# Routing on the unnormalised tokens: the first tile's expert choice beside the last output product, and a tenth place for expert weights

## The chip, the cores and the metric

The kernel runs on one core of a Trainium2 chip. The metric is the device time of one execution in microseconds (us), median of the runs shown. A profiled execution gives the trace; its own time stands beside its span below. PE is TensorE, PEld its weight loads, DVE VectorE, ACT ScalarE, POOL GpSimd, SP SyncE.

## The reference

Two layers, each a mixer and a mixture of 32 experts (4 groups of 8), over 256 tokens of width 1024 in float32. Each token takes two experts of one group.

```python
def reference(x, attn_norm_g, w_in, ..., final_norm_g):
    for l in range(DEPTH):                       # 2 layers, 256 tokens, width 1024
        h = _rmsnorm(x, attn_norm_g[l])
        x = x + _mixer(h, w_in[l], ...)          # window attention and a gated recurrence, then merged @ w_out
        h = _rmsnorm(x, ffn_norm_g[l])
        y = _hier_moe(h.reshape(B * L, D), w_router_group[l], ..., w_expert_down[l])
        x = x + y.reshape(B, L, D).astype(x.dtype)
    return _rmsnorm(x, final_norm_g)

def _hier_moe(xf, w_rg, b_rg, w_re, b_re, w_gate, w_up, w_down):
    p_g = jax.nn.softmax((xf @ w_rg).astype(jnp.float32) + b_rg.astype(jnp.float32), axis=-1)
    p_top, g_top = lax.top_k(p_g, 1)             # one of 4 groups
    logits_e = jnp.einsum('td,gde->tge', xf, w_re).astype(jnp.float32) + b_re.astype(jnp.float32)
    logits_e = jnp.take_along_axis(logits_e, g_top[:, :, None], axis=1)[:, 0]
    w_top, e_top = lax.top_k(jax.nn.softmax(logits_e, axis=-1), TOP_K)   # two of its 8 experts
    w_top = w_top / jnp.sum(w_top, axis=-1, keepdims=True)
    weights = (p_top * w_top).reshape(-1)
    ...
        return (jax.nn.silu(hb @ w_gate[e]) * (hb @ w_up[e])) @ w_down[e]
```

## The kernel before

Tokens lie in two tiles of 128 (`NT = 2`), the width in eight chunks of 128 (`KC = 8`). Each engine has its program written out in order by hand, and semaphores (`wait`, `inc`) join them: nothing reorders an engine's work.

A layer has three stages. In the **mixing stage** TensorE runs 21 units of the input projection, attention and recurrence between them, two up projections and the product with `w_out` (`mix_out`), first both halves of tile 0, then each 512-column half of tile 1. SyncE loads the weights into six slots of 2 MB (`ring`), in order.

In the **router stage** VectorE adds the product to the residual `x` (`mixed`), ScalarE takes the sum of squares, VectorE forms the inverse root and writes the normalised tile `xn` (`mix_and_normalise`); TensorE transposes it (`turn`), VectorE multiplies by the norm's gain into `hT` (`turned`), TensorE forms 36 router logits a token (`logits`). Then `route` picks group and experts for both tiles at once, a chain of small VectorE instructions each waiting on the one before (`link`, `first_of`); `places` counts tokens ahead of each with small matmuls; `select` writes a 0/1 matrix that takes an expert's tokens (at most 32, `SLOTS`) out of `xn` by a matmul (`gather`). `stay_warm` multiplies constants meanwhile.

In the **expert stage** each expert has three matrices of 2 MB: gate, up, down. Nine places hold three experts: six ring slots, `late0`, `late1` and `gate`. All nine are requested before the router stage ends. From the fourth expert on SyncE requests a matrix when its place is free, in the order gate, up, down:

```python
for k, d, src in expert_loads(l, e, 3 * third_of(l, g)):
    wait(sp, "down_mm" if k == 2 else "gu_mm", l, e - 2)
    sp.dma_start(d, src).then_inc(landed[3 * third_of(l, g) + k], 16)
```

So expert 3's gate and up wait for the end of expert 0's product `gate_up`, its down for the end of expert 0's `down`. For each expert TensorE runs `gate_up` (L674), `gather` for the next expert (L658), `hid_turn` (L688), `down` (L696) and `add_up` (L709). TensorE's program holds experts 0 and 1 in full, then four passes of a loop over six experts, then the last six.

GpSimd loads the router matrix `wr` in five small transfers early in each layer, and the final norm's gain `fin_g` (512 KB as spread over partitions) once layer 1's logits are done. `hT` also serves as `merged`, the operand of `mix_out`.

## Time and profile before

| | |
|---|---|
| median of 3 runs | 1438.23 us (1437.64 to 1440.43) |
| profiled execution, its own time | 1444.66 us |
| its span, first to last instruction | 1442.7 us |
| PE busy | 1185.1 us (82%) |
| DVE busy | 501.4 us (35%) |
| ACT busy | 343.1 us (24%) |
| HBM read | 466.11 MB, 324 GB/s over the span |
| mean granted TensorE clock | 0.935 |

The profiled execution took 6.43 us more than the median and 1.96 us more than its span. The busy shares are means over stages of different kinds, so they have to be read stage by stage.

### The profile page before, as it was taken

Reading aid. Unit: us, or ns where it says so; the run is one execution under the profiler, and the core shown is the slowest. Engines: PE = TensorE matmul, PEld = TensorE weight load, DVE = VectorE, ACT = ScalarE, POOL = GpSimd, SP = SyncE. Lnnn points to the kernel's source line nnn. Section 1 sums busy time; section 2 is a strip of 40 time slices with the busy share of each in tenths; the row PEclk is TensorE's granted clock in tenths of the full one; section 3 lists DMA queues with packets and bytes.
Section 4 is the critical chain, followed back from the end, with each engine's and each line's share of the span. In section 5 each row is a group of like instructions: output and inputs, shape, how many; then the busy total and the mean of one; then the engine's idle time right before and its main releaser. Section 6 shows DMA issues by size and latency. Waiting matters only on the chain.

```text
span 1442.7 us, 26943 instructions
## 1 busy us (share of the span) xinstructions
PE 1185.1 (82%) x11337; PEld 751.2 (52%) x11337; DVE 501.4 (35%) x1162; ACT 343.1 (24%) x988; POOL 13.4 (1%) x21
## 2 busy tenths in 40 slices
PE   6999999898677776767689999998977677676765
PEld 5878885444343333334377888844433343333333
DVE  2463442453323232222335535324433223232323
ACT  1346740121111111111104467201211111111112
POOL 1000000000000000000010000000000000000000
PEclk9999999899988998999889999998999889998987
DMA  9723364599999999999993233565999999999995
GB/s 306 274 84 121 118 233 175 193 424 426 425 426 427 425 427 425 427 424 425 411 310 117 88 117 127 226 257 235 424 422 429 423 427 426 426 427 425 425 425 227
DMA packets 65492, 468.18 MB, mean 325 GB/s; under 512 B 5080, under 2 KB 7184, under 8 KB 32656
## 3 DMA queue, kind: packets, MB, share of 16 engines
q1 hardware_dynamic: 64224, 466.30, 79.1%
q0 software_dynamic: 464, 0.82, 0.3%
q8 instruction: 54, 0.88, 0.3%
q10 hardware_dynamic: 736, 0.06, 0.0%
q14 instruction: 14, 0.11, 0.0%
HBM read 466.11 MB, written 1.05 MB: 324 GB/s over the span
## 4 chain that ended last, share of the span: by engine, by line
PE 58%; DMA 16%; DVE 12%; issue 10%; ACT 4%; SPq 0%; ACTq 0%; DVEq 0%
PE score L674 16%; DMA late<-in_w_expert_up 15%; PE unit L472 13%; PE unit L469 7%; PE turn L696 6%; DVE yaT L1545 5%; PE out L623 2%; PE unit L623 2%; PE turn L688 2%; DVE ft L1547 1%; DVE yaT L1546 1%; ACT qT L1066 1%; PE score L552 1%; PE score L607 1%; PE unit L595 1%
## 5 line engine op out<-in xcount | busy, mean ns | idle before, releaser
L674 PE MATMUL score<-ring,qT 128*32 128x256 f32 x2816 | 202.0, 448 | 111.3 <-issue 108.7
L674 PEld LDWEIGHTS score<-ring,qT 128*32 128x32 f32 x2816 | 116.8, 128 | 194.2 <-issue 163.2
L1544 DVE TENSOR_SCALAR yaT<-yaT 64x256 f32<-64x256 f32 x64 | 18.3, 285 | 545.4 <-ACT qT L1066 545.4
L472 PE MATMUL unit<-hT,ring 128*128 128x256 f32 x896 | 199.0, 380 | 0.0
L472 PEld LDWEIGHTS unit<-hT,ring 128*128 128x128 f32 x896 | 168.2, 190 | 24.8 <-issue 3.0
L658 PE MATMUL score<-xn,ft 128*32 128x256 f32 x1024 | 129.7, 636 | 1.4 <-DVE ft L1523 0.9
L674 PE MATMUL score<-late,qT 128*32 128x256 f32 x1280 | 91.0, 444 | 44.8 <-issue 28.4
L1065 ACT ACTIVATE yaT<-score 64x256 f32<-64x256 f32 x64 | 24.2, 378 | 427.8 <-PE score L674 427.8
L1545 DVE RECIPROCAL yaT<-yaT 64x256 f32<-64x256 f32 x64 | 111.7, 1745 | 2.2
L469 PE MATMUL unit<-ring,hT 128*128 128x256 f32 x448 | 102.1, 389 | 1.9 <-DVE hT L1284 1.6
L469 PEld LDWEIGHTS unit<-ring,hT 128*128 128x128 f32 x448 | 86.8, 196 | 15.7 <-DVE hT L1284 2.4
L674 PEld LDWEIGHTS score<-late,qT 128*32 128x32 f32 x1280 | 50.7, 127 | 84.4 <-issue 69.0
L696 PE MATMUL turn<-ring,ft 128*32 128x256 f32 x1408 | 86.1, 382 | 8.8 <-issue 3.0
L709 PE MATMUL unit<-junk,at_sb 32*128 32x256 f32 x512 | 72.5, 400 | 1.0 <-ACT junk L1119 1.0
L688 PEld LDWEIGHTS turn<-const,ft 128*128 128x128 f32 x128 | 20.2, 207 | 101.6 <-issue 101.6
L709 PE MATMUL out<-junk,at_sb 32*128 32x256 f32 x512 | 72.5, 400 | 0.0
L688 PE MATMUL turn<-const,ft 128*128 128x128 f32 x128 | 30.5, 320 | 42.6 <-DVE ft L1547 42.5
L696 PEld LDWEIGHTS turn<-ring,ft 128*32 128x32 f32 x1408 | 41.4, 109 | 42.8 <-ACT ft L1075 15.3
L658 PEld LDWEIGHTS score<-xn,ft 128*32 128x32 f32 x1024 | 29.2, 118 | 60.6 <-issue 59.5
L1072 ACT ACTIVATE qd<-score 128x256 f32<-128x256 f32 x64 | 24.6, 384 | 144.1 <-PE score L658 144.1
L1094 ACT ACTIVATE junk<-turn 128x256 f32<-128x256 f32 x60 | 23.1, 384 | 127.1 <-PE turn L696 127.1
L709 PEld LDWEIGHTS unit<-junk,at_sb 32*128 32x128 f32 x512 | 43.7, 184 | 13.6 <-issue 10.1
(220 smaller groups left out, 1250.4 us busy)
## 6 DMA issues: line engine op xcount, KB each, us to landing
ring<-in_w_expert_gate SPq DMA_DIRECT2D x44, 2048.0 KB, 33.8
ring<-in_w_expert_up SPq DMA_DIRECT2D x44, 2048.0 KB, 38.2
ring<-in_w_expert_down SPq DMA_DIRECT2D x42, 2048.0 KB, 36.9
ring<-in_w_in SPq DMA_DIRECT2D x20, 2048.0 KB, 18.9
late<-in_w_expert_gate SPq DMA_DIRECT2D x20, 2048.0 KB, 33.5
late<-in_w_expert_up SPq DMA_DIRECT2D x20, 2048.0 KB, 38.0
gate<-in_w_expert_down SPq DMA_DIRECT2D x20, 2048.0 KB, 36.7
ring<-in_w_out SPq DMA_DIRECT2D x4, 2048.0 KB, 7.9
```

What stands on the lines that cost most here:

```text
L469: m = pe.matmul(b[:, 256 * a:256 * a + 256], hT[:, c, P * a:P * a + P], w[:, c, c0:c0 + 256], start=(c == 0), stop=(c == KC - 1))
L472: m = pe.matmul(b[:, 256 * a:256 * a + 256], w[:, c, c0 + P * a:c0 + P * a + P], hT[:, c, :], start=(c == 0), stop=(c == KC - 1))
L623: m = pe.matmul(ACC[tt][half][:, :], merged[:, c, P * tt:P * tt + P], w[:, c % 4, 512 * half:512 * half + 512], start=(c == 0), stop=(c == ...
L658: m = pe.matmul(part(GB, 0)[32 * q:32 * q + 32, :], sel[:, b, tt, :], xn[:, tt, :].rearrange("p (f c) -> p c f", c=KC)[:, 2 * q:2 * q + 2, :],
L674: m = pe.matmul(part(HB, b)[32 * q:32 * q + 32, :], hs[:, b, c % 2, c // 2, :], (wg, wu)[q // 2][:, c, 256 * (q % 2):256 * (q % 2) + 256], ...
L688: m = pe.transpose(HT_B[:, P * j:P * j + P], hid[:, b, j::2], ident)
L696: m = pe.matmul(part(YB, b)[32 * q:32 * q + 32, :], hidT[:, b, j, 32 * half:32 * half + 32], wd[:, half, j, 256 * q:256 * q + 256], start= ...
L709: return pe.matmul(part(SUMS[q], tt), selT[32 * q:32 * q + 32, b, tt, :], ysb[32 * q:32 * q + 32, b, :], start=start, stop=True, skip_grou ...
L1065: A(eg[0:64, b, :], part(HB, b)[0:64, :], ACT.Exp, scale=-1.0)
L1072: return A(hrow, part(GB, 0), ACT.Copy)
L1094: inc(A(ysb[:, b, :], part(YB, b), ACT.Copy), "y_in")
L1545: own(V.reciprocal(g, g))
```

## The change

- `logits` works on the transposed, unnormalised `x` (`turn_mixed`, copied to `rawT` by `turned_mixed`). The norm's gain is multiplied into `wr` once a layer on VectorE, and the inverse root enters as a scalar of the first instruction of `route`. `wr` is loaded with a row's chunk in front of its partition (`(c p)` for `(p c)`).
- `gather` reads `x`; `select_tile` writes the inverse root where `select` wrote 1. `weigh` makes its matrix from positions and weights, no longer from `sel`.
- `route`, `place`, `select_tile`, `weights` and `places` work on one tile. TensorE's order is: half of tile 1's first product, transposes of tile 0, the other half, tile 0's logits, four chunks of the second product, a transpose group, two chunks, `places` of tile 0, two chunks; then the rest for tile 1. The gather of tile 0 stands behind `stay_warm`.
- `xn` and `hT` become one tile `wide`. When both tiles' logits are done it is a tenth place, for the gate matrix of expert 3; SyncE requests it there. Expert 3's up and down follow as before.
- TensorE's program holds experts 0 to 7 in full, and three passes of the loop; SyncE's holds experts 3 to 5 in full.
- `fin_g` is requested after expert 3's `gate_up` of layer 1. ScalarE's squares go to `og`; one more row transfer on ScalarE's queue brings the gain for `wr`.

The overflow path is changed alike and no expert load of it shows in the page before. Of replaced functions the new lines stand:

```diff
-FIRST_E, LAST_E, STEP_E = 2, 6, 6
+FIRST_E, LAST_E, STEP_E = 8, 6, 6
+WIDE_E = 3
...
+wide = sb("wide", [P, SLOT_W])
+xn = wide[:, 0:NT * D].rearrange("p (t d) -> p t d", t=NT)
+hT = wide[:, NT * D:SLOT_W].rearrange("p (c s) -> p c s", c=KC)
+wide_gate = wide[:, :].rearrange("p (c f) -> p c f", c=KC)
...
+LB = UB
+POS_B = [OB[0][:, 0:NE], SB[1][:, 0:NE]]
...
-        def expert_in(e, g):
-            for k, d, src in expert_loads(l, e, 3 * third_of(l, g)):
+        wait(sp, "logit_mm", l, NT)
+        sp.dma_start(wide_gate, list(expert_loads(l, WIDE_E, 0))[0][2]).then_inc(s_wide, 16)
+        def expert_in(e, g, parts=range(3)):
+            for k, d, src in list(expert_loads(l, e, 3 * third_of(l, g)))[parts[0]:]:
                 wait(sp, "down_mm" if k == 2 else "gu_mm", l, e - 2)
                 sp.dma_start(d, src).then_inc(landed[3 * third_of(l, g) + k], 16)
-        with sp.Fori(0, (NE - 5) // 3) as i:
+        for e in range(DEPTH_E, 2 * DEPTH_E):
+            expert_in(e, e % 3, range(1, 3) if e == WIDE_E else range(3))
+        with sp.Fori(1, (NE - 5) // 3) as i:
             for g in range(3):
                 expert_in(i * 3 + 3 + g, g)
...
+    def turn_mixed(l, parts):
+        for g in parts:
+            tt, q = g // 2, g % 2
+            if g != 1:
+                wait(pe, "x_mixed", l, (1, 1, 2, 3)[g])
+            if g >= 2:
+                wait(pe, "h_in", l, 4 + g - 1)
+            for c in range(4):
+                m = pe.transpose(TB[q][:, P * c:P * c + P], x[:, tt, P * (4 * q + c):P * (4 * q + c) + P], ident)
+            inc(m, "turned")
...
+    def mix_out(l, tt, halves, chunks=range(KC)):
+        for c in chunks:
             n = W_IN_LOADS + 2 + c // 4
...
+            if (tt, half) != (1, 1) and c == KC - 1:
+                inc(m, "wout0_mm")
+    def logits(l, tt, chunks=range(KC)):
+        for c in chunks:
+            if c % 4 == 0:
+                wait(pe, "h_in", l, 4 + 2 * tt + c // 4 + 1)
+            if tt == 0 and c == 0:
+                wait(pe, "wr_in", l, 1)
+            m = pe.matmul(LB[tt][:, 0:GROUPS + NE], rawT[:, c, P * tt:P * tt + P], wr[:, c, :],
                           start=(c == 0), stop=(c == KC - 1))
+            if c == KC - 1:
+                inc(m, "logit_mm")
...
+    def stay_warm(l):
+        wait(pe, "x_mixed", l, 3)
         for _ in range(3):
+            pe.matmul(OB[1][:, :], ident, const[:, 0:512], start=True, stop=True)
...
+    def places(l, tt):
+        wait(pe, "mask_in", l, tt + 1)
...
+        if tt == 0:
+            inc(pe.matmul(POS_B[0], bef, mh[:, 0, :], start=True, stop=True), "pos_mm")
+            pe.matmul(POS_B[1], one, mh[:, 0, :], start=True, stop=False)
+        else:
+            inc(pe.matmul(POS_B[1], bef, mh[:, 1, :], start=False, stop=True), "pos_mm")
+            pe.matmul(COUNT_B, one, mh[:, 0, :], start=True, stop=False)
+            inc(pe.matmul(COUNT_B, one, mh[:, 1, :], start=False, stop=True), "count_mm")
+    def gather(b, tiles=range(NT)):
+        for tt in tiles:
             for q in range(4):
                 m = pe.matmul(part(GB, 0)[32 * q:32 * q + 32, :], sel[:, b, tt, :],
+                              x[:, tt, :].rearrange("p (f c) -> p c f", c=KC)[:, 2 * q:2 * q + 2, :],
                               start=(tt == 0), stop=(tt == NT - 1))
...
+    def gate_up(b, s0, wide_one=False):
+        wg, wu = wide_gate if wide_one else slot3(s0, KC, FE), slot3(s0 + 1, KC, FE)
...
         s0, counts = loaded(l, third, g)
+        at_wide = isinstance(e, int) and e == WIDE_E
         for k in range(2):
-            pe.wait_ge(landed[s0 + k], counts[k])
+            if k == 0 and at_wide:
+                pe.wait_ge(s_wide, (l + 1) * 16)
...
-        mix_out(l, 1, (0,))
-        turn(l, 1, 0)
-        mix_out(l, 1, (1,))
+        mix_out(l, 1, (0,), range(4))
+        turn_mixed(l, (0, 1))
+        mix_out(l, 1, (0,), range(4, KC))
         logits(l, 0)
-        turn(l, 1, 1)
-        logits(l, 1)
-        stay_warm()
-        places(l)
+        mix_out(l, 1, (1,), range(4))
+        turn_mixed(l, (2,))
+        mix_out(l, 1, (1,), range(4, 6))
+        places(l, 0)
+        mix_out(l, 1, (1,), range(6, KC))
+        logits(l, 1, range(4))
+        turn_mixed(l, (3,))
+        logits(l, 1, range(4, KC))
+        stay_warm(l)
+        wait(pe, "sel_first", l, 1)
+        gather(0, range(1))
+        places(l, 1)
         wait(pe, "sel_in", l, 1)
-        inc(gather(0), "gather_mm")
+        inc(gather(0, range(1, NT)), "gather_mm")
         wait(pe, "rows_in", l, 1)
         inc(rows_turn(), "rows_turned")
         for e in range(FIRST_E):
-            expert(l, e, 0, e, e, first=(e == 0), second=(e == 1))
+            expert(l, e, e // 3, e % 3, e % 2, first=(e == 0), second=(e == 1))
         with pe.Fori(0, LOOPS_E) as i:
...
         root(l, 4, 0, 1)
+        wait(act, "x_mixed", l, 2)
+        inc(square(x[:, 1, 0:512], ogf[:, 0:512], ssh[:, 0:1]), "squares")
+        route_exp(l, 0)
+        wait(act, "x_mixed", l, 3)
+        inc(square(x[:, 1, 512:D], ogf[:, 512:D], ssh[:, 1:2]), "squares")
+        wait(act, "mean_in", l, 5)
+        wait(act, "squares", l, 4)
+        inc(A(rs1[:, 1:2], ssh[:, 1:2], ACT.Ln, scale=1.0 / D, bias=rs0[:, 0:1]), "root_log")
+        wait(act, "root_log", l, 5)
+        inc(A(rs1[:, 1:2], rs1[:, 1:2], ACT.Exp, scale=-0.5), "root")
+        route_exp(l, 1)
+    def route_exp(l, tt):
+        wait(act, "gsub", l, tt + 1)
+        inc(A(gexp[:, tt, :], gexp[:, tt, :], ACT.Exp, accum_out=psum_g[:, tt:tt + 1]), "gexp")
+        wait(act, "e2sub", l, tt + 1)
+        inc(A(e2[:, tt:tt + 1], e2[:, tt:tt + 1], ACT.Exp), "e2exp")
...
+    def mix_and_route(l):
         wait(dve, "wout0_mm", l, 1)
         mixed(l, 0, (0, 1), 1)
+        turned_mixed(l, 0)
+        turned_mixed(l, 1)
         inverse_root(l, 4, 0, 1, D)
         wait(dve, "wout0_mm", l, 2)
         mixed(l, 1, (0,), 2)
+        route(l, 0)
+        turned_mixed(l, 2)
+        wait(dve, "squares", l, 3)
+        inc(V.tensor_scalar(rs0[:, 0:1], ssh[:, 0:1], 1.0 / D, EPS, ALU.mult, ALU.add), "mean_in")
+        place(l, 0)
+        inc(select_tile(0, 0, 0), "sel_first")
+        weights(l, 0)
         wait(dve, "wout_mm", l, WO_PARTS)
         mixed(l, 1, (1,), 3)
+        turned_mixed(l, 3)
         inverse_root(l, 5, 1, 2, D)
+        route(l, 1)
...
+    def turned_mixed(l, g):
+        tt, q = g // 2, g % 2
+        wait(dve, "turned", l, 4 + g + 1)
+        inc(V.tensor_copy(rawT[:, 4 * q:4 * q + 4, P * tt:P * tt + P],
+                          TB[q][:, :].rearrange("p (c s) -> p c s", c=4)), "h_in")
...
+    def last_tie(tt, values, best, n):
+        tv = tie[:, tt, 0:n]
+        link(V.scalar_tensor_tensor(out=tv, in0=values, scalar=best, in1=C("falling")[:, NE - n:NE],
+                                    op0=ALU.is_equal, op1=ALU.mult))
+        link(V.tensor_reduce(cmax[:, tt:tt + 1], tv, AX_X, ALU.max))
+        return tv, cmax[:, tt:tt + 1]
+    def route(l, tt):
+        wait(dve, "logit_mm", l, tt + 1)
+        lt, mt = lg[:, tt, :], masked[:, tt, :]
+        one_m1, one_m, gt = m1h[:, tt, :], mh[:, tt, :], ohg[:, tt, :]
+        gm, t1, t2 = gmax[:, tt:tt + 1], m1[:, tt:tt + 1], m2[:, tt:tt + 1]
+        link(V.scalar_tensor_tensor(out=lt, in0=LB[tt][:, 0:GROUPS + NE], scalar=rstd[:, tt:tt + 1], in1=bias[:, l, :],
+                                    op0=ALU.mult, op1=ALU.add))
+        link(V.tensor_reduce(gm, lt[:, 0:GROUPS], AX_X, ALU.max))
+        tv, c = last_tie(tt, lt[:, 0:GROUPS], gm, GROUPS)
+        link(V.tensor_scalar(gt, tv, c, NEG, ALU.is_lt, ALU.mult))
+        link(V.tensor_tensor(mt.rearrange("p (g e) -> p g e", g=GROUPS),
+                             lt[:, GROUPS:].rearrange("p (g e) -> p g e", g=GROUPS), bc(gt, EPG), ALU.add))
+        link(V.tensor_reduce(t1, mt, AX_X, ALU.max))
+        tv, c = last_tie(tt, mt, t1, NE)
+        link(V.tensor_scalar(one_m1, tv, c, None, ALU.is_equal))
+        link(V.scalar_tensor_tensor(out=mt, in0=one_m1, scalar=NEG, in1=mt, op0=ALU.mult, op1=ALU.add))
+        link(V.tensor_reduce(t2, mt, AX_X, ALU.max))
+        tv, c = last_tie(tt, mt, t2, NE)
+        inc(V.scalar_tensor_tensor(out=one_m, in0=tv, scalar=c, in1=one_m1, op0=ALU.is_equal, op1=ALU.add), "mask_in")
+        inc(V.tensor_scalar(gexp[:, tt, :], lt[:, 0:GROUPS], gm, None, ALU.subtract), "gsub")
+        inc(V.tensor_tensor(e2[:, tt:tt + 1], t2, t1, ALU.subtract), "e2sub")
+    def place(l, tt):
+        wait(dve, "pos_mm", l, tt + 1)
+        wait(dve, "mask_in", l, tt + 1)
+        link(V.scalar_tensor_tensor(out=posm[:, tt, :], in0=POS_B[tt], scalar=1.0, in1=mh[:, tt, :],
+                                    op0=ALU.add, op1=ALU.mult))
+    def weights(l, tt):
+        w1t, w2t = w1[:, tt:tt + 1], w2[:, tt:tt + 1]
+        wait(dve, "gexp", l, tt + 1)
+        wait(dve, "e2exp", l, tt + 1)
+        link(V.tensor_scalar(w1t, e2[:, tt:tt + 1], 1.0, psum_g[:, tt:tt + 1], ALU.add, ALU.mult))
+        link(V.reciprocal(w1t, w1t))
+        V.tensor_tensor(m2h[:, tt, :], mh[:, tt, :], m1h[:, tt, :], ALU.subtract)
+        link(V.tensor_tensor(w2t, w1t, e2[:, tt:tt + 1], ALU.mult))
+        link(V.tensor_scalar(wsel[:, tt, :], m1h[:, tt, :], w1t, None, ALU.mult))
+        link(V.scalar_tensor_tensor(out=wsel[:, tt, :], in0=m2h[:, tt, :], scalar=w2t, in1=wsel[:, tt, :],
+                                    op0=ALU.mult, op1=ALU.add))
...
+    def select_tile(b, column, tt):
+        return V.tensor_scalar(sel[:, b, tt, :], C("iota"), posm[:, tt, bass.ds(column, 1)], rstd[:, tt:tt + 1],
+                               ALU.is_equal, ALU.mult)
...
     def weigh(b, column):
+        for tt in range(NT):
+            m = V.tensor_scalar(selw[:, b, tt, :, :], C("iota").unsqueeze(1).broadcast_to([P, 4, SLOTS]),
+                                posm[:, tt, bass.ds(column, 1)], wsel[:, tt, bass.ds(column, 1)],
+                                ALU.is_equal, ALU.mult)
+        return m
...
+        dve.wait_ge(s_wr, (l + 1) * 16 * 5)
+        inc(V.tensor_tensor(wr[:, :, :], wr[:, :, :], bc(cols[:, 24 + KC * l:24 + KC * l + KC], GROUPS + NE), ALU.mult),
+            "wr_in")
...
+        for i, src in enumerate([t["w_router_group"][l].rearrange("(c p) g -> p c g", p=P)] +
+                                [t["w_router_expert"][l, g].rearrange("(c p) e -> p c e", p=P)
...
-    wait(pool, "logit_mm", DEPTH - 1, 1)
+    wait(pool, "gu_mm", DEPTH - 1, WIDE_E + 1)
```

## Rows read from the trace of the kernel before

**Rows 1.** Page, part 2: the span in 40 slices, bytes moved in each.
```profile
GB/s 306 274 84 121 118 233 175 193 424 426 425 426 427 425 427 425 427 424 425 411 310 117 88 117 127 226 257 235 424 422 429 423 427 426 426 427 425 425 425 227
```

**Rows 2.** Windows: length; busy of PE, PEld, DVE, ACT, POOL; clock, DMA share, GB/s.
```profile
282.00:698.00 416.00, 313.20 (x3962) 160.04 (x3962) 123.82 (x281) 64.53 (x177) 0.00 (x0) 0.92 1.01 425
994.00:1411.00 417.00, 315.31 (x3967) 161.37 (x3967) 123.80 (x281) 64.53 (x177) 0.00 (x0) 0.92 1.01 425
```

**Rows 3.** Timeline of SyncE: issues of expert loads, start us, us.
```profile
255.74 0.38 SPq L361 DMA_DIRECT2D ring<-in_w_expert_down  x1
280.31 0.35 SPq L390 DMA_DIRECT2D ring<-in_w_expert_gate  x1
...
286.91 0.38 SPq L390 DMA_DIRECT2D ring<-in_w_expert_down  x1
...
968.18 0.38 SPq L361 DMA_DIRECT2D ring<-in_w_expert_down  x1
992.30 0.34 SPq L390 DMA_DIRECT2D ring<-in_w_expert_gate  x1
```

**Rows 4.** Windows of the stage between last product and first freed place, layer 0.
```profile
255.74:280.31 24.57, 19.51 (x139) 12.82 (x138) 11.43 (x51) 2.07 (x8) 0.00 (x0) 0.72 0.35 145
265.00:270.00 5.00, 5.00 (x11) 2.41 (x10) 3.56 (x19) 0.41 (x2) 0.00 (x0) 0.58 0.01 3
```

**Rows 5.** Timeline of TensorE, layer 0: start us, us, first idle and releaser.
```profile
67.24 7.17 PE L472 MATMUL unit<-hT,ring 128*128 128x256 f32 x32
...
247.79 1.05 PE L448 MATMUL turn<-const,xn 128*128 128x128 f32 x8
248.68 7.03 PE L623 MATMUL out<-ring,hT 128*128 128x512 f32 x16
255.54 1.87 PE L634 MATMUL score<-wr,hT 128*128 128x36 f32 x16
...
262.30 3.63 PE L634 MATMUL score<-wr,hT 128*128 128x36 f32 x16 [0.78 <-DVE hT L1284]
265.73 4.55 PE L642 MATMUL unit<-const 128*128 128x512 f32 x6
...
271.04 0.39 PE L649 MATMUL score<-hv,const 128*128 128x32 f32 x2
...
272.54 2.02 PE L658 MATMUL score<-xn,ft 128*32 128x256 f32 x16 [0.45 <-DVE ft L1523]
275.07 0.69 PE L666 MATMUL score<-const,qd 128*128 128x128 f32 x2 [0.51 <-ACT qd L1072]
276.44 3.66 PE L674 MATMUL score<-ring,qT 128*32 128x256 f32 x64 [0.68 <-DVE qT L1537]
...
286.67 3.64 PE L674 MATMUL score<-ring,qT 128*32 128x256 f32 x64
```

**Rows 6.** Timeline of VectorE, layer 0.
```profile
131.59 1.23 DVE L1421 TENSOR_TENSOR late<-late 128x1024 f32<-128x1024 f32 x1 [2.24 <-ACT late L1046]
...
255.74 0.69 DVE L1261 TENSOR_TENSOR x<-x,out 128x512 f32<-128x512 f32 x1 [5.75 <-PE out L623]
...
261.55 0.69 DVE L1284 TENSOR_TENSOR hT<-turn,gains 128x512 f32<-128x512 f32 x1 [0.16 <-PE turn L448]
265.96 0.23 DVE L1464 TENSOR_TENSOR hv<-score,bias 128x72 f32<-128x72 f32 x1 [3.72 <-PE score L634]
...
270.52 0.22 DVE L1479 TENSOR_TENSOR hv<-hv 128x64 f32<-128x64 f32 x1
```

**Rows 7.** Queues by kind, 976 to 984 us: packets, MB, share of 16 engines.
```profile
q0 software_dynamic: 144, 0.52, 20.3%
```

**Rows 8.** Windows of the first mixing stage, beside and behind the load of the router matrix.
```profile
30.00:38.00 8.00, 8.00 (x38) 7.04 (x38) 3.94 (x11) 0.60 (x1) 0.38 (x1) 1.00 1.08 255
56.00:58.00 2.00, 2.00 (x14) 1.50 (x13) 0.10 (x1) 1.80 (x3) 0.00 (x0) 1.00 0.18 61
```

**Rows 9.** Queues by kind, 300 to 360 us.
```profile
q8 instruction: 6, 0.10, 0.7%
```

More of the change, by code:

```diff
@@ L91, in loads_before @@
 def loads_before(l, s):
-    return sum(mixer_loads(k, s) + sum(third_of(k, e % 3) == s // 3 for e in range(NE)) for k in range(l))
+    return sum(mixer_loads(k, s) + sum(third_of(k, e % 3) == s // 3 for e in range(NE)) - (s == 3 * third_of(k, 0))
+               for k in range(l))
 def constants():
@@ L626, in mix_out @@
                         inc(m, "wout_mm")
-                if (tt, half) != (1, 1):
-                    inc(m, "wout0_mm")
-            def logits(l, tt):
-                wait(pe, "h_in", l, 6 + 2 * tt)
-                pe.wait_ge(s_wr, (l + 1) * 16 * 5)
-                for c in range(KC):
-                    m = pe.matmul(SB[0][:, 64 * tt:64 * tt + 36], hT[:, c, P * tt:P * tt + P], wr[:, c, :],
+                    if (tt, half) != (1, 1) and c == KC - 1:
+                        inc(m, "wout0_mm")
@@ L639, in stay_warm @@
-            def stay_warm():
+                    if c == KC - 1:
+                        inc(m, "logit_mm")
+            def stay_warm(l):
+                wait(pe, "x_mixed", l, 3)
                 for _ in range(3):
-                    pe.matmul(UB[0][:, :], ident, const[:, 0:512], start=True, stop=True)
-            def places(l):
-                wait(pe, "mask_in", l, 1)
+                    pe.matmul(OB[1][:, :], ident, const[:, 0:512], start=True, stop=True)
+            def places(l, tt):
+                wait(pe, "mask_in", l, tt + 1)
@@ L654, in gather @@
-            def gather(b):
-                for tt in range(NT):
+                if tt == 0:
[5 more added lines that the diff above has]
+                    inc(pe.matmul(COUNT_B, one, mh[:, 1, :], start=False, stop=True), "count_mm")
@@ L714, in loaded @@
                 s0 = 3 * third_of(l, g)
-                return s0, [(third + loads_before(l, s) + mixer_loads(l, s) + 1) * 16 for s in range(s0, s0 + 3)]
+                fewer = [1 if k == 0 and g == 0 and not (isinstance(third, int) and third < 2) else 0 for k in range(3)]
+                return s0, [(third + (loads_before(l, s0 + k) + mixer_loads(l, s0 + k) + 1 - fewer[k])) * 16 for k in range(3)]
             def overflow(l):
@@ L932, in squares_mixed @@
                 wait(act, "x_mixed", l, 1)
[L933 removed]
+                inc(square(x[:, 0, :], ogf[:, 0:D], ss[:, 0:1]), "squares")
                 root(l, 4, 0, 1)
[L935 to L939 removed]
+                wait(act, "x_mixed", l, 2)
[14 more added lines that the diff above has]
+                inc(A(e2[:, tt:tt + 1], e2[:, tt:tt + 1], ACT.Exp), "e2exp")
             def root(l, k, a, b):
@@ L1494, in weights @@
-            def weights(l):
-                for tt in range(NT):
-                    V.tensor_scalar(wsel[:, tt, :], m1h[:, tt, :], w1[:, tt:tt + 1], None, ALU.mult)
-                wait(dve, "count_mm", l, 1)
-                link(V.tensor_copy(count, COUNT_B))
-                for tt in range(NT):
-                    m = V.scalar_tensor_tensor(out=wsel[:, tt, :], in0=m2h[:, tt, :], scalar=w2[:, tt:tt + 1],
-                                               in1=wsel[:, tt, :], op0=ALU.mult, op1=ALU.add)
-                link(m)
+            def last_tie(tt, values, best, n):
[4 more added lines that the diff above has]
+                return tv, cmax[:, tt:tt + 1]
@@ L1672, in _ @@
                     merge(l, i)
[L1673 to L1676 removed]
+                mix_and_route(l)
                 wait(dve, "rows_turned", l, 1)
```

161 lines of the change are left out of this document (52 added, 109 removed).

## The prediction

> **What bounds the kernel now.** I read first the page's slices: about 425 GB/s in two long stretches, a quarter of that before each [rows 1]. The windows of those stretches show the DMA engines busy throughout and TensorE for 313.20 of 416 us [rows 2]. So the expert stage is bound by its stream of weights: it ends later or earlier as that stream starts later or earlier, or has more or fewer bytes. A 2 MB matrix (2.097 million bytes) takes 4.93 us at 425 GB/s, an expert 14.8.
>
> Then the timeline of SyncE, for what starts the stream. The last of the nine early requests goes out at 255.74, at the end of the last output product; the next, expert 3's gate, at 280.31, when expert 0's gate_up has ended. That is 24.57 us, and 24.12 in layer 1 [rows 3]. In between the engines of DMA run dry: 3 GB/s from 265 to 270 [rows 4]. This stage, a chain over TensorE, VectorE and ScalarE, is what the change can shorten, and its idle DMA time is what a tenth place can use. TensorE's mean clock there is 0.72: the second tile's logits take 3.63 us at the half level (1.2 GHz), the first's 1.87 at the full one [rows 4, 5].
>
> **The router stage after the change.** TensorE gets work ahead of the last product's end. Tile 0's logits: 1.8. One group of four transposes, half of the eight in 0.89 us (247.79 to 248.68): 0.45; the other eight only replace eight that stood there. Two counting matmuls, between 0.2 and 0.39 each: 0.45. Together 2.7 us later [rows 5].
>
> Behind the product the chain is:
> residual add 0.69 and its signal 0.75; four transposes 0.5; copy of 128x512 like the present 0.69, 0.75; second half of the logits 0.95; end of the inverse root 0.1 [rows 5, 6].
> Choice: `route` now issues 22 instructions from 265.96 to 270.74, 0.217 each [rows 6]. The new chain for one tile has fifteen to the mask; I take 0.23 because none overlap in pairs any more: 3.45 (bounds 3.0 and 3.9).
> First counting matmul, position, selection: 1.0, with two small instructions that stand ahead of the position.
> Gather of one tile, half of 2.02: 1.0. Rows out 0.5, rows turned and tokens scaled 1.37 at the half level, 1.1 at the full one: 1.65 together. gate_up up to SyncE's request, 276.44 to 280.31: 3.87 [rows 3, 5].
> The sum is 14.0, with 2.7 ahead of it 16.7, against 24.57 and 24.12: gains of 7.9 and 7.4, 15.3 for both layers.
>
> What covers the rest: tile 0's choice (3.45) lies beside the second product (6.87 us), and its places matmul stands 5.6 us behind its logits, so 2.1 us are spare; without that cover it would cost up to 3.45. VectorE then still does position, selection and weights of tile 0, some 1.9 us, beside the last two chunks (1.72) and the counting matmuls: it may hold the residual add by 0 to 0.5; I take 0. `stay_warm`, six records in 4.55 us mostly at the half level [rows 5], would take 2.6 at the full one (three times 0.86, of the product's 6.87 for eight); with tile 0's gather behind it 3.6, beside 3.55 of choice. I take it as hidden: TensorE works almost without pause up to there, while now it stands idle before the clock falls.
>
> In the Trainium skill, "VectorE: DVE Perf Modes", section "The TRN2 errata — SBUF-src ops pay a fixed extra latency per instruction", splitting small operands speaks against the change: a small operation's cost is mostly per instruction, so two chains replace one and only hiding the first can pay. The trace agrees: 0.22 us for 64 columns, 0.23 for 72 [rows 6]. By that rule the sum stands as it is; with cost in proportion to width the chain would be about 1.7 and the time near 1414.5. Nothing below uses this.
>
> **The tenth place.** Expert 3's gate is requested about 3.1 us behind the product's end. Expert 1's up and down go first; in the trace they are through by 265, 9.3 us behind the product. Counted from 255.74 the tenth then ends near 14.2, or 15 if expert 1's up goes out as much later as its part of the product, and the restart is asked for at 16.7: about 2 us spare; a deficit would cost its own length. The restarted stream is one matrix shorter: 4.93 less. But its second request, expert 3's down, comes 6.60 us after the first (280.31 to 286.91) [rows 3], and only one matrix, not two, now stands before it: DMA waits 6.60 − 4.93 = 1.67. Expert 4's gate is free at 10.23 (276.44 to 286.67 [rows 5]), before the down has passed. Net 3.26 a layer, 6.5 in all; bounds 0 (the pause takes it all) and 4.93 (none) a layer.
>
> **What else moves.** `fin_g` leaves idle DMA time for the full stream: 0.52 MB, 20.3% of 8 us, 1.6 us of all engines in layer 1 [rows 7] (at 425 GB/s it would be 1.2). Multiplying `wr` (288 elements) falls in a 2.24 us gap of VectorE [rows 6]: 0, at most 0.69 a layer, what 512 elements take. `wr`'s new order may mean smaller reads: in the 8 us of its load now DMA moves 255 GB/s, 3.2 us short of 425 [rows 8]. Eight times that would put the early projection weights, complete at 57, some 22 us later; the fourth is needed at 67.24 [rows 5, 8], so 0, at most about 2. The second scalar in `select_tile` and `weigh` rides in instructions that exist, on an engine busy 123.82 of 416 us: 0. One more row transfer at the start and ScalarE's other square buffer: 0, since neither engine waits on them in the order of the code.
>
> **Sum.** 15.3 + 6.5 − 1.6 = 20.2. From 1444.66 that is 1424.5; the median lies 6.43 lower: **1418 us**. Bounds: with the clock, the choice, late adds and no net from the tenth place all bad, about 1432; all good, about 1412.
>
> **Rivals.**
> *The clock falls in the wait for tile 1's choice* (13%). For: the stage has done so before. Then `stay_warm` takes its present 4.55, tile 0's gather ends 2.0 behind the mask, rows turn 0.25 slower: 2.3 a layer, 1422.6.
> *The tenth place is eaten up* (12%): the tenth load is still under way at the restart, or the pause is the whole 4.93. For: the pause is certain and the spare 2 us are thin; against: each would have to be some 3 us worse. 1418 + 6.5 = 1424.5.
> *Both, or an even longer chain* (3%): 1425 to 1435.
> *No change* (3%): the end does not follow the stream's start. Near 1438 plus the 1.6 of `fin_g`. Against it: DMA full from 282 to 698 without a pause.
> *Slower* (4%): code. Six more experts of TensorE's program must be fetched while the stream is full. Now the fetch queue moves 6 packets, 0.10 MB, from 300 to 360 [rows 9], about one an expert, and gate_up still starts every 10.23 us [rows 5]. TensorE has 14.8 − 10.23 = 4.6 us an expert to spare; a packet held behind two loads (9.9) would take 5.3 more than that, stop DMA for 32 us a layer and give 1482. It decides from about 6.3 us a packet, where six experts lose the layer's 10.1.
> The Trainium skill, "Runtime: NRT & Kernel Launch", section "Instruction fetch mechanics", says that straight code is fetched ahead while the page in hand runs, and that taken branches break this; by that rule the longer straight part costs nothing. The trace agrees as far as the unhindered 10.23 goes.
>
> **How the numbers follow.** The forecast has 65%, its own range 1413 to 1422. The range 1412 to 1426 takes in the clock and the tenth-place cases and the good bound. 0.2%, 2.9 us, is about what a measurement of this kernel can tell from no change. Faster is the forecast and the first three rivals: 93%; same 3%; slower 4%.
>
> **What would show it.** Product's end to the request after expert 0's gate_up near 14.0 (SyncE's timeline); fifteen instructions of choice near 3.45; clock full up to gate_up; one expert-gate request about 3 us behind the product, and DMA busy to within 3 us of the restart; then a pause of about 1.7 between expert 3's up and down; 425 GB/s to the end of the stage; a `fin_g` transfer inside layer 1's stream. It would be wrong if VectorE, in its fixed order, holds tile 1's residual add, if TensorE waits at the first `places`, or if the stream stops again after the restart.

## The result, and the profile after

The changed kernel takes **1433.08 us** (median of 10 runs, 1430.41 to 1436.23), the kernel before 1439.52 (10 runs, 1437.47 to 1444.01): a ratio of **0.9952**, 95% interval 0.9941 to 0.9963. That is 6.4 us faster, where 20.2 were forecast, and outside the range. The profiled execution took 1433.47 us, near its median, with a span of 1431.7.

Page of the changed kernel, bytes moved in 40 slices, and the queue that brings instructions; below it the same queue on the page of the kernel before:

```profile
GB/s 310 266 72 140 120 235 177 243 426 423 423 427 420 426 424 422 426 423 423 408 335 119 89 118 118 236 188 352 421 425 425 424 427 424 426 426 427 426 423 232
...
q8 instruction: 85, 1.39, 0.4%
```
```profile
q8 instruction: 54, 0.88, 0.3%
```

Against [rows 1] the slices ahead of the streams are fuller (243 for 193, 352 for 235), as meant; but some slices of the first stream stand at 420 to 423 where before all were 424 to 427.

SyncE's timeline of the changed kernel, layer 0 and then layer 1 [rows 3]:

```profile
259.37 0.38 SPq L369 DMA_DIRECT2D ring<-in_w_expert_down  x1
262.81 0.33 SPq L396 DMA_DIRECT2D wide<-in_w_expert_gate  x1
275.75 0.33 SPq L401 DMA_DIRECT2D ring<-in_w_expert_up  x1
284.05 0.38 SPq L401 DMA_DIRECT2D ring<-in_w_expert_down  x1
...
968.33 0.38 SPq L369 DMA_DIRECT2D ring<-in_w_expert_down  x1
971.76 0.33 SPq L396 DMA_DIRECT2D wide<-in_w_expert_gate  x1
983.00 0.33 SPq L401 DMA_DIRECT2D ring<-in_w_expert_up  x1
989.76 0.38 SPq L401 DMA_DIRECT2D ring<-in_w_expert_down  x1
```

From the last product's end (the first of each four) to the restart (the third) it is 16.38 and 14.67 us, where it was 24.57 and 24.12. From the restart to the next request it is 8.30 and 6.76. Windows of the changed kernel: router stage of layer 0, the hole behind its restart, router stage of layer 1 [rows 4]:

```profile
259.37:275.75 16.38, 14.02 (x115) 7.74 (x115) 8.59 (x38) 2.00 (x8) 0.00 (x0) 0.90 0.78 318
282.00:286.00 4.00, 4.00 (x60) 2.24 (x56) 0.00 (x0) 0.38 (x1) 0.00 (x0) 0.74 0.32 84
968.33:983.00 14.67, 12.31 (x114) 6.80 (x114) 8.49 (x38) 1.99 (x8) 0.00 (x0) 1.00 0.86 350
```

The DMA share of the stage rose from 0.35 to 0.78 and 0.86. The granted clock (seventh figure) is 0.90 in layer 0 and 1.00 in layer 1. What lies behind 0.90 is on TensorE's timeline, expert 0's gate_up and down in layer 0, then in layer 1 [rows 5]:

```profile
270.35 5.35 PE L706 MATMUL score<-ring,qT 128*32 128x256 f32 x64 [0.68 <-DVE qT L1629]
...
280.51 3.50 PE L728 MATMUL turn<-ring,ft 128*32 128x256 f32 x32
...
979.29 3.66 PE L706 MATMUL score<-ring,qT 128*32 128x256 f32 x64 [0.68 <-DVE qT L1629]
...
987.77 1.93 PE L728 MATMUL turn<-ring,ft 128*32 128x256 f32 x32
```

Tile 1's choice on VectorE, first instruction and mask [rows 6], fifteen instructions over 3.6 us:

```profile
262.89 0.26 DVE L1537 SCALAR_TENSOR_TENSOR hv<-unit,small,bias 128x36 f32<-128x36 f32 x1 [0.41 <-PE unit L662]
...
266.28 0.25 DVE L1550 SCALAR_TENSOR_TENSOR hv<-hv,small 128x32 f32<-128x32 f32 x1
```

So the router stage came out nearly as forecast, and yet layer 0's last up matrix (expert 31's) landed at 702.9, against about 704 in both profiles of before. What was won at the restart was given back in the stream. The queues in 240 us in its middle, 390 to 630 (packets, MB, share of 16 engines), first of the kernel before, then of the changed one [rows 9]:

```profile
q1 hardware_dynamic: 9072, 102.26, 100.8%
```
```profile
q1 hardware_dynamic: 9051, 101.31, 100.2%
q8 instruction: 22, 0.36, 0.6%
```

Before, no instruction is fetched there: TensorE's loop of six experts runs round from what it holds. After, 22 packets are fetched, and the weights' queue moves 0.95 MB less, 2.2 us at 425 GB/s. The landing records of the trace show more. A load is spread over 16 DMA engines, and each sets a mark when its share has landed. For the last up matrix the first and the last mark are 3.8 us apart in the kernel before and 8.7 in the changed one.

The Trainium skill, "DMA: Bandwidth & Descriptors", section "Why a DMA increments its semaphore by 16 and not by 1", says that the engines of one transfer finish independently and only all marks together mean that the data are there. The trace agrees: the sixteenth mark stands at 702.90, and TensorE starts on that matrix at 702.99, having waited for it:

```profile
702.99 3.66 PE L706 MATMUL score<-ring,qT 128*32 128x256 f32 x64 [1.49 <-DMA ring<-in_w_expert_up]
```

### The profile page after: what moved, and what is told of

It is laid out like the page before. It is cut to its first block, busy times and chain, and to the rows that moved or that the text cites. A ratio compares the mean times of both kernels' runs of the same rounds, so it can differ in the third digit from the quotient of the medians.

```text
span 1431.7 us, 26929 instructions
## 1 busy us (share of the span) xinstructions
PE 1176.7 (82%) x11337; PEld 742.9 (52%) x11337; DVE 520.6 (36%) x1190; ACT 343.6 (24%) x996; POOL 13.4 (1%) x21
## 4 chain that ended last, share of the span: by engine, by line
PE 53%; DMA 28%; DVE 9%; issue 6%; ACT 3%; SPq 0%; DVEq 0%; ACTq 0%
DMA ring<-in_w_expert_up 19%; PE score L706 13%; PE unit L498 13%; PE unit L495 7%; DMA late<-in_w_expert_up 6%; PE turn L728 4%; DVE yaT L1637 4%; DMA ring<-in_w_expert_gate 3%; PE out L649 2%; PE unit L649 2%; PE turn L720 1%; PE score L578 1%; DMA ring<-in_w_in 1%; PE score L633 1%; DVE ft L1639 1%
## 5 line engine op out<-in xcount | busy, mean ns | idle before, releaser
L498 PE MATMUL unit<-wide,ring 128*128 128x256 f32 x896 | 199.0, 380 | 0.0
L498 PEld LDWEIGHTS unit<-wide,ring 128*128 128x128 f32 x896 | 168.2, 190 | 24.8 <-issue 3.0
L690 PE MATMUL score<-x,ft 128*32 128x256 f32 x1024 | 130.1, 636 | 6.6 <-issue 6.2
L495 PE MATMUL unit<-ring,wide 128*128 128x256 f32 x448 | 102.7, 391 | 2.9 <-DMA ring<-in_w_in 1.7
L495 PEld LDWEIGHTS unit<-ring,wide 128*128 128x128 f32 x448 | 87.3, 197 | 16.8 <-DVE wide L1357 3.3
L690 PEld LDWEIGHTS score<-x,ft 128*32 128x32 f32 x1024 | 29.1, 118 | 65.9 <-issue 65.4
L1131 ACT ACTIVATE qd<-score 128x256 f32<-128x256 f32 x64 | 24.5, 383 | 144.4 <-PE score L690 144.4
```

Source lines behind the costliest of these rows:

```text
L495: m = pe.matmul(b[:, 256 * a:256 * a + 256], hT[:, c, P * a:P * a + P], w[:, c, c0:c0 + 256], start=(c == 0), stop=(c == KC - 1))
L498: m = pe.matmul(b[:, 256 * a:256 * a + 256], w[:, c, c0 + P * a:c0 + P * a + P], hT[:, c, :], start=(c == 0), stop=(c == KC - 1))
L690: m = pe.matmul(part(GB, 0)[32 * q:32 * q + 32, :], sel[:, b, tt, :], x[:, tt, :].rearrange("p (f c) -> p c f", c=KC)[:, 2 * q:2 * q + 2, ...
L1131: return A(hrow, part(GB, 0), ACT.Copy)
```

## The experiments

Eleven kernels and a second profile of the kernel before were run in three groups, each beside the kernel before (medians of its runs 1438.14, 1440.92 and 1440.28).

**The kernel before, a second profile.** 

> The kernel before once more, for a second profile of it (the first lies 6.4 us above the median of its runs, the sum of the prediction was made against it). If the router stages of the first profile are typical, the stretch from the last product's end to the restart request is again 24.6 and 24.1 us, and the difference lies in the streams; if they are not, the stretches are 2 to 3 us a layer shorter, and the gain of the router's part was overstated by as much.


1439.44 us, span 1437.4. The router stages are 24.33 and 23.86 us, so the gain there was not overstated. The 5.2 us to the first profile lie in the stretches from a restart to the layer's end (1.5 each), layer 1's mixing (1.8) and the router stages (0.5). Layer 0's loads landed alike (expert 31's up 423.9 and 424.1 us behind the restart): in the first profile TensorE was late, as expert 30's gate_up ran in part at 1.2 GHz, 5.99 us for 3.66. This profile, near the median, is the base of what follows.

**Only the longer program.**

```diff
-FIRST_E, LAST_E, STEP_E = 2, 6, 6      # kernel before
+FIRST_E, LAST_E, STEP_E = 8, 6, 6
-expert(l, e, 0, e, e, first=(e == 0), second=(e == 1))
+expert(l, e, e // 3, e % 3, e % 2, first=(e == 0), second=(e == 1))
```

> The kernel before with only the list of unrolled experts lengthened from two to eight on TensorE's program and nothing else touched. Theory (the longer program is fetched again in layer 0's loop and takes its time from the weights): instruction packets on queue 8 between 360 and 630 us, of which the kernel before has none, and a time 2 to 5 us above it. Rival (the place of the loop in the program does not matter; the missing time lies in the router stage and the pause behind the restart): within 1 us of the kernel before.


1447.91 us, ratio **1.0055** (1.0036 to 1.0074): 7.9 us slower than before, more than the 2 to 5 expected. Its queues from 390 to 630:

```profile
q1 hardware_dynamic: 9010, 101.35, 100.2%
q8 instruction: 22, 0.36, 0.6%
```

The same 22 packets as in the changed kernel, with neither router nor tenth place changed. Its last up matrix has marks 9.2 us apart and lands 429.1 us behind the restart, in the kernel before 424.1. The rival is out. Of 8.6 us between this profile and the second of the kernel before, 5.2 and 0.7 lie in the two expert stages and 2.2 in layer 1's mixing stage; that this part comes from the code is not shown, as the stage took 238.4 and 236.6 us in the two profiles of the kernel before.

**The router's part alone**, without tenth place and longer program; `fin_g` too is requested where it was before, once layer 1's logits are done.

```diff
-FIRST_E, LAST_E, STEP_E = 8, 6, 6      # changed kernel
+FIRST_E, LAST_E, STEP_E = 2, 6, 6
...
-wait(sp, "logit_mm", l, NT)
-sp.dma_start(wide_gate, list(expert_loads(l, WIDE_E, 0))[0][2]).then_inc(s_wide, 16)
...
-wait(pool, "gu_mm", DEPTH - 1, WIDE_E + 1)
+wait(pool, "logit_mm", DEPTH - 1, NT)
```

> The changed kernel without its tenth place: expert 3's gate matrix goes to its old slot, and two experts are unrolled as before. Theory (longer program costs what the tenth place brings): the restart still gains some 4.6 us in layer 0 and 6.5 in layer 1 against the kernel before, so about 11 us below it, 1428 to 1430, faster than the changed kernel. Rival (the tenth place brings something, code costs nothing): slower than the changed kernel by 2 to 3 us, 1435 to 1436.


1428.34 us, ratio **0.9926** (0.9912 to 0.9940): 10.6 us (8.6 to 12.7) faster than before, and faster than the whole change. SyncE's timeline, layer 0:

```profile
257.55 0.38 SPq L369 DMA_DIRECT2D ring<-in_w_expert_down  x1
272.23 0.33 SPq L398 DMA_DIRECT2D ring<-in_w_expert_gate  x1
272.60 0.43 SPq L398 DMA_DIRECT2D ring<-in_w_expert_up  x1
278.98 0.38 SPq L398 DMA_DIRECT2D ring<-in_w_expert_down  x1
```

14.68 us to the restart, in layer 1 14.69, with the clock at 1.00. One packet from 390 to 630. The price of what the change adds to it (longer program, and `fin_g` in the stream) is thus above what the tenth place brought.

**The change with a program no longer than before.**

```diff
-FIRST_E, LAST_E, STEP_E = 8, 6, 6      # changed kernel
+FIRST_E, LAST_E, STEP_E = 4, 4, 6
```

> The changed kernel with four experts unrolled ahead of the loop and four behind it (before: two and six; the change: eight and six), so that TensorE's program is no longer than that of the kernel before, with the tenth place kept. Theory (fetching): no instruction packets inside layer 0's loop after its first pass, and 3 to 5 us below the changed kernel, 1428 to 1430. Rival: within 1 us of the changed kernel's 1433.


1426.20 us, ratio **0.9903** (0.9883 to 0.9923), the lowest ratio of all and some 7 us below the changed kernel, where 3 to 5 were expected. From 390 to 630:

```profile
q1 hardware_dynamic: 9144, 102.31, 100.9%
```

No fetch, and the weights move as before. The last up matrix lands 422.5 us behind the restart; in the changed kernel it takes 427.2.

**Length or place of the loop.** Two kernels as long as the change's: ten experts ahead of the loop and four behind, and four ahead and ten behind.

```diff
-FIRST_E, LAST_E, STEP_E = 8, 6, 6      # changed kernel
+FIRST_E, LAST_E, STEP_E = 10, 4, 6     # the one
+FIRST_E, LAST_E, STEP_E = 4, 10, 6     # the other
```

> The changed kernel with ten experts unrolled ahead of TensorE's loop and four behind it: a program as long as that of the change, and two passes of the loop as in it, but the loop begins two experts later. Theory A (it is the length): fetched in every pass of layer 0 as in the changed kernel, within 1.5 us of it, ratio to the kernel before 0.995. Theory B (it is where the loop begins): at this place the body stays, no instruction packets between 450 and 630 us, and about 5 us below the changed kernel, ratio 0.991 to 0.992.

> The changed kernel with four experts unrolled ahead of TensorE's loop and ten behind it: as long as the change's program (eight and six) and with its two turns more of straight code, but the loop begins where it began in the kernel with four and four. Theory A (the length of the whole program decides): instruction packets in every pass of layer 0's loop, ratio to the kernel before near 0.995. Theory B (where the loop begins decides): none between 390 and 540 us, ratio near 0.991.


The first: 0.9939 (0.9923 to 0.9956), fetched in each pass of layer 0 (24 packets from 360 to 630), none from 1250 to 1340. So there theory A's packets came. The second: 0.9935 (0.9910 to 0.9961); its queues from 390 to 630, and in layer 1 from 1090 to 1330:

```profile
q1 hardware_dynamic: 9132, 102.08, 100.8%
q8 instruction: 5, 0.08, 0.1%
...
q1 hardware_dynamic: 9009, 101.34, 100.2%
q8 instruction: 23, 0.38, 0.7%
```

Here layer 0's loop stays (the five packets are the straight code behind it), and layer 1's is fetched in every pass instead: the fetching has gone over to the other layer, though both loops are the same and the program is as long as the change's. So it is the place of a loop in the program, not the length as such, that decides. The packets show it; the times don't, as both intervals take in 0.995, and the second just reaches 0.991. My expected time for theory B, 0.991, was missed by the median, since I had not thought of layer 1.

**The loop moved by a little**, with 128 instructions that are jumped over.

```diff
+with pe.Fori(0, 1) as z:
+    with pe.If(z > 0):
+        for _ in range(128):
+            pe.nop()
+    with pe.Else():
+        pe.nop()
 with pe.Fori(0, LOOPS_E) as i:
```

> The changed kernel with 128 instructions that are never executed (a branch jumps over them) between the eight unrolled experts and the loop, in both layers, so that only the address of the loop moves, by less than the bytes of one expert. If the loop's address against the pieces in which code is fetched decides, the fetches inside layer 0's loop change: most or all of the 24 packets between 360 and 630 us are gone, and the time is up to 5 us below the changed kernel. If it is the amount of code alone, there are as many as in the changed kernel, and the time is the changed kernel's or up to 2 us above it (two branches).


0.9950 (0.9927 to 0.9973), 23 packets from 390 to 630: unchanged. This shift does not help; which places are good stays open.

**Another matrix in the tenth place.** Expert 3's down instead of its gate, so that gate and up can both be asked for at the restart.

```diff
...
-sp.dma_start(wide_gate, list(expert_loads(l, WIDE_E, 0))[0][2]).then_inc(s_wide, 16)
+sp.dma_start(wide_down, list(expert_loads(l, WIDE_E, 0))[2][2]).then_inc(s_wide, 16)
...
-expert_in(e, e % 3, range(1, 3) if e == WIDE_E else range(3))
+expert_in(e, e % 3, range(2) if e == WIDE_E else range(3))
...
```

> The changed kernel with expert 3's down matrix in the tenth place in place of its gate matrix, so that at the restart both its gate and its up matrix can be asked for (9.9 us of transfers, where one is 4.9) and the next slots come free by the second gate and up stage. Theory (the pause behind the restart, 1.8 to 3.6 us a layer, is lost time): 1.3 us a layer or more comes back, 2.5 to 4 us below the changed kernel, 1429 to 1430.5. Rival (the pause is made good elsewhere, since TensorE runs ahead of the stream then): within 1 us of the changed kernel.


1430.31 us, 0.9937 (0.9923 to 0.9951): 2.1 us below the changed kernel by the ratios, where 2.5 to 4 were expected, and with overlapping intervals. Its requests behind the restart of layer 0:

```profile
275.21 0.34 SPq L401 DMA_DIRECT2D ring<-in_w_expert_gate  x1
275.60 0.43 SPq L401 DMA_DIRECT2D ring<-in_w_expert_up  x1
287.11 0.33 SPq L401 DMA_DIRECT2D ring<-in_w_expert_gate  x1
```

The next request comes 11.9 us behind the restart, with 9.86 us of transfers ahead of it: a pause of 2.0 in place of 3.4 (8.30 less 4.93).

**TensorE kept at work in the gaps**: 256-column products to a free bank, one ahead of the turn of the rows, one behind it, three ahead of the first turn of hidden rows.

```diff
+def keep_warm(n):
+    for _ in range(n):
+        pe.matmul(OB[1][:, 0:256], ident, const[:, 0:256], start=True, stop=True)
...
```

> The changed kernel with five dummy products of 256 columns more in the gaps in which TensorE waits for the router (one ahead of the turn of the rows, one behind it, three ahead of the first turn of the hidden rows). Theory (the first gate and up stage and the first down stage of layer 0 run at half clock because the engine waited just before): granted clock 1.00 from 255 to 290 us, the gate and up stage 3.66 in place of 5.35 and the down stage 1.93 in place of 3.50, restart 1.7 us sooner, pause as short as in layer 1, 2 to 3 us below the changed kernel, ratio 0.993 to 0.994. Rival (the low clock does not come from these gaps): no change, ratio 0.995.


1429.88 us, 0.9929 (0.9914 to 0.9943), about 3 us below the changed kernel; the intervals just touch. Its TensorE, layer 0:

```profile
266.51 0.60 PE L676 MATMUL out<-const 128*128 128x256 f32 x2
267.35 3.66 PE L711 MATMUL score<-ring,qT 128*32 128x256 f32 x64 [0.24 <-DVE qT L1638]
...
273.27 1.56 PE L676 MATMUL out<-const 128*128 128x256 f32 x6
...
275.82 1.93 PE L733 MATMUL turn<-ring,ft 128*32 128x256 f32 x32
```

Gate_up and down run at 2.4 GHz and the restart stands 14.67 behind the product. Of the eight profiles with the new router stage and without these products, three show the clock at 1.2 GHz in layer 0's first gate_up (5.3 us), two ahead of it in `stay_warm` (4.52 for 2.82), three not at all; of the three profiles with them none does. That speaks for the theory, but three are few, and a fall in `stay_warm` lies ahead of the products.

**The three repairs together**, and two of them.

```diff
-FIRST_E, LAST_E, STEP_E = 8, 6, 6      # changed kernel; first kernel also with the down matrix
+FIRST_E, LAST_E, STEP_E = 4, 4, 6
+keep_warm(1)    # ahead of and behind the turn of the rows; 3 ahead of the first hidden turn
```

> Three edits on the changed kernel together: four experts unrolled ahead and four behind, the tenth place for expert 3's down matrix, and the five dummy products. If fetching, pause and low clock are three separate losses, their sizes add: 5 to 7 us, 1.5 to 3 us and 2 to 3 us below the changed kernel, 1420 to 1424, ratio to the kernel before 0.987 to 0.990. If they share a cover, it stands where the shorter program alone did, ratio 0.990.

> The changed kernel with four experts unrolled ahead and four behind and the five dummy products, the tenth place left to the gate matrix. If the two losses are separate, 5 to 7 and 2 to 3 us below the changed kernel: 1423 to 1426, ratio 0.988 to 0.990. If the low clock of the first expert costs nothing where the stream is not fetched into (it only makes a pause that the end of the layer hides), ratio 0.990 to 0.991 as with the short program alone.


1426.26 us, 0.9907 (0.9888 to 0.9926), and 1426.97, 0.9906 (0.9886 to 0.9926): no better than the short program alone, so the sizes don't add. In all three (these two and the short program) the last gate_up of layer 0 waits 0.61 us for VectorE and not for a load: TensorE's own chain, not the stream, ends that layer then. What holds that chain up is the gate_up before it, expert 30's. It ran in part at 1.2 GHz, having been idle for 4.35 to 5.92 us, and took 5.52 to 6.50 us for 3.66. In the short program, experts 30 and 31:

```profile
686.45 6.15 PE L706 MATMUL score<-ring,qT 128*32 128x256 f32 x64 [4.35 <-issue]
...
697.87 3.66 PE L706 MATMUL score<-ring,qT 128*32 128x256 f32 x64 [0.61 <-DVE qT L1629]
```

The last up matrix had landed at 696.15, 1.7 us earlier.

**The tenth place by itself**: router's part, four and four, no tenth place, `fin_g` again requested where it was before.

> The changed kernel without its tenth place and with four experts unrolled ahead of the loop and four behind, so that it differs from the changed kernel at four and four by the tenth place alone. By the prediction's terms (4.9 us a layer less a pause of 1.7, and 1.6 in the last layer) it lies 4.9 us above that kernel, 1431 where that one had 1426. By the pause as the traces show it (3.5 us in layer 0 where the clock falls, 1.8 in layer 1) and the last experts, which TensorE and not the stream ended, it lies 1 to 3 us above it, 1427 to 1429, ratio 0.992 to 0.993.


1430.66 us, 0.9925 (0.9904 to 0.9946), against 0.9903 with the tenth place: 3 us, but the intervals overlap, so the times don't settle its worth. The traces give it below.

What ties these runs together: instruction packets, first and last mark of expert 31's up in layer 0, and the time from the restart to its last mark.

```
kernel                        packets 390-630   marks apart   restart to last mark
before, second profile               0             4.0 us         424.1 us
before, longer program              22             9.2            429.1
changed                             22             8.7            427.2
router's part alone                  1             4.2            424.2
changed, ten and four               22             8.7            427.4
changed, four and ten                5             5.4            423.9
changed, 128 jumped over            23             8.3            425.3
changed, dummy products             23             8.7            425.5
changed, four and four               0             3.6            422.5
four and four, dummy products        0             3.6            420.6
```

Two effects can be told apart here. Fetching: 5.0 us in the kernel before, 4.7 in the changed one, 4.9 with the dummy products. The clock in layer 0's first expert, which the dummy products keep up: 1.6 with fetching, 1.9 without. These are differences of single profiles. And in the kernel before the first mark comes 420.1 us behind the restart, with the longer program 419.9: the engine that is first loses nothing, the last one 5.0. The 22 packets took 24.5 us of the engines' time; spread evenly over 16 that would be 1.5 us each. Which engine carried which packet the landing records don't tell.

## Why the prediction was wrong

Stage by stage in us, from the profile nearest each median (the router alone: the fastest of its six runs, 3.4 below its median):

```
stage                        before, 2nd   changed   predicted change   measured   router alone
to layer 0's product end        255.76      259.37        +2.7           +3.6         +1.8
to its restart                   24.33       16.38       -10.6           -8.0         -9.7
to layer 1's first unit         447.95      451.22        -3.3           +3.3         +0.1
to its product end              236.59      241.36        +2.7           +4.8         +2.7
to its restart                   23.86       14.67       -10.1           -9.2         -9.2
to the end                      448.9       448.7         -1.7           -0.2         -0.1
sum                                                      -20.2           -5.7        -14.4
```

The largest part of the 14.5 us between forecast and profile, 6.6, lies in layer 0's expert stage, from its restart to layer 1's first unit.

**What failed first: the code at nothing.** The sum has no term for the longer program. The prediction fetched the six more experts' code once and asked only if a late packet would hold TensorE, a rival of 4% that decides at 6.3 us a packet. It did not ask what the longer straight part does to the loop behind it. The row that it took for this, 300 to 360 us, could not tell: in the kernel before the fetching of the straight part ends there, with no packet from 358 to 637. That loop, held in layer 0 before, was fetched again in every pass, and the price was paid on another engine than the rival named: some DMA engines fall behind, step by step as packets come, and a load waits for its last mark. Against the short program the changed kernel's stream took 4.7 us longer in layer 0 (427.2 for 422.5) and 1.6 in layer 1 (433.6 for 432.0 from restart to the last mark of all, marks 5.3 for 3.6 apart). By the times 7 us lie between the two (0.9952 and 0.9903, from different groups of runs), and 7.9 between the kernel before and the same with nothing but the longer program. Of 6.7 between the two profiles, 3.0 and 1.4 lie in the expert stages; 2.1 lie ahead of layer 0's router stage, and nothing shows that these come from the code.

The rule from the Trainium skill that I set beside this step, "Runtime: NRT & Kernel Launch", section "Instruction fetch mechanics", goes on that a taken branch to a page outside the window held must fetch first. By it the loop's way back is the place to look, and the changed kernel's 22 packets agree; the kernel before took the same way back with none, over a loop of six experts, so whether a loop pays is measured here, not deduced.

**Second, the tenth place's net of 3.26 in layer 0.** Its pause was put at 1.67, from requests at full clock. In layer 1 it was 6.76 − 4.93 = 1.8, and with the short program that stream is 1.8 shorter than in the second profile of before (432.0 for 433.8) where 1.66 was forecast (`fin_g` included): near, but the first profile of before had 431.6 there, so the size is not settled. In layer 0 gate_up and down ran at 1.2 GHz, the pause was 3.4, and the net 1.6 (424.1 to 422.5). That is the rival "the tenth place is eaten up" by half. With the short program and the dummy products, at full clock, the pause was 1.8 and the net 3.5 (424.1 to 420.6): the term holds where the clock stays up. But TensorE's chain then ended layer 0, as its clock fell at expert 30, so little of this reached layer 1: with the short program its first unit comes 448.2 us behind the restart, before 447.95.

**Third, the clock, in part the rival of 13%.** It did not fall in the wait for the choice: `stay_warm` took 2.82 us at full clock, 2.6 forecast. It fell behind it, in layer 0's gate_up: 5.35 for 3.66, 1.7 late at the restart. In two of the other kernels it did fall where the rival had it, in `stay_warm`, with 16.2 us to the restart. With the short gaps filled it did not fall there in three profiles.

**Small ones.** The stage without that fall is 14.67 where 14.0 was summed (the choice 3.6 for 3.45). The product's end moved by 3.6 and 4.8 instead of 2.7; over the profiles of this order it came at 256.4 to 260.4 in layer 0, and why it varies was not tried.

**What did not fail: the deduction.** The 6.43 us between the first profile of before and its median are no part of the miss. The gain forecast, 20.2, and the gain measured, 6.4, both go from median to median, and the router stages from which most of it was read are within 0.3 us of the second profile's.

**What held**: what bounds the kernel (but for layer 0's end, which TensorE's chain set in the short program); the router's chain, forecast at 15.3 for both layers and 14.4 in the profile of the router alone (10.6, at most 12.7, by its times: some 3 us of that profile are one run's luck); tile 0's choice hidden; the tenth request 3.4 us behind the product for 3.1; `fin_g` inside layer 1's stream.

## What to carry to other kernels

Where a kernel is bound by its transfers, count instruction fetches among them, and look after every change of the program's length, also of one that adds no work, whether a loop that was held is now fetched in each pass: the queue's rows in the middle of the loop say so at once. A load is as late as its slowest engine, so small extra traffic that falls unevenly on the engines costs more than its bytes: 0.36 MB would take 0.8 us at 425 GB/s, and the last load came 5.0 later. And a load that lands sooner gains nothing where another engine's chain ends the stage: look at what the last instructions of a stage wait for, in the kernel that is to gain.

## What the runs showed of the hardware

- In the kernel before with the longer program, 22 fetched packets, 0.36 MB, cost the weights 0.91 MB in 240 us (102.26 to 101.35) and the last load 5.0 us (424.1 to 429.1). 20 of the packets took 1.0 to 1.1 us of an engine, two 1.4 and 1.8, and the marks of later loads drew apart in steps as packets came: from 2.7 to 4.2 us behind the packet at 372.9, later to 5.8, 7.7 and 9.2. They did not draw together again before the stream's end.
- Whether a loop is held depended on where it begins. With the layer's loop behind 2 or 4 experts layer 0 fetched nothing in its middle, behind 8 or 10 it did in every pass; layer 1's, the same loop further on, was free of it in its middle in all kernels but two: the one with four and ten, and the short one with the dummy products, where 8 packets came from 1250 to 1340, though it differs from the short one, which had none, by five small products a layer. What makes a place good was not found.
- The same order of work had the clock at 1.2 GHz for a while in layer 0's router stage in five of eight profiles, at 2.4 throughout in three. In layer 1's first gate_up it had 1.2 in none, but in one (ten and four) right behind it, with the next request 8.16 us behind the restart for 6.76. It is a term of 1.7 us that comes and goes between kernels.
- Near layer 0's end the clock was at 1.2 GHz for a part of expert 30's gate_up in seven of all fourteen profiles, the first of the kernel before among them: 5.35 to 6.50 us for 3.66, after 2.3 to 5.9 us idle.
